# Layer 1's first norms split over VectorE and GpSimd, the first projections in more PSUM banks, and one store issued later

### Which function is being tuned?

```python
def rms_norm(x, w):
    y = x * rsqrt(mean(x * x, axis=-1) + EPS)
    return y * w

def modulate(x, norm_w, shift, scale):
    return rms_norm(x, norm_w) * (1 + scale) + shift

def channel_mixer(h, w1, w2):
    return square(relu(h @ w1)) @ w2

# layer 0: pooling mixer and latent attention, then the MLP
x = x + g1 * pool_mla(modulate(x, norm_mix_0, sh1, sc1))
x = x + g2 * channel_mixer(modulate(x, norm_mlp_0, sh2, sc2), w_mlp1_0, w_mlp2_0)
# layer 1: q, k, v of 16 heads, q and k normed by head, neighbourhood attention, then the MLP
h = modulate(x, norm_mix_1, sh1, sc1)          # the norms "c0" to "c3" of the kernel
q, k, v = split(h @ w_in_1, 3)
q, k = rms_norm(q, na_q_norm), rms_norm(k, na_k_norm)
x = x + g1 * (neighbourhood_attention(q, k, v) @ w_out_1)
x = x + g2 * channel_mixer(modulate(x, norm_mlp_1, sh2, sc2), w_mlp1_1, w_mlp2_1)
```

### What was edited?

The norms c0 to c3 are scaled on two engines: VectorE takes the even chunks (with the modulation, as before) and GpSimd the odd ones (by the inverse root alone; ScalarE then applies the modulation in the add). There are four temporaries instead of three. VectorE's part of c0 and c1 is placed between the last four evacuations of the segment two after its own; that of c2 and c3 comes after the MLP. ScalarE's add for c3 is placed in two halves behind the first two steps of the prologue. In the prologue the projections use three banks (5, 6, 4), the sums for the norms banks 1 and 2, and the values banks 3 and 7. In layer 0, `scratch(1)` moves on SyncE's queue from before the attention loop to step 6 of it.

```diff
 def a_add(name):
-    return N_ORDER if name[0] in "pc" and name != "pre" else A_ADD
+    if name[0] == "c":
+        return tuple(range(8))
+    return N_ORDER if name == "p" else A_ADD
+
+C_DVE, C_POOL = (0, 2, 4, 6), (1, 3, 5, 7)
+
+def c_slot(c):
+    return c % 2 * 2 + c // 2 % 2
...
+        ntmp[0].append(put("tmp_m3", 512))
...
         def tmp_before(name, c):
+            if name[0] == "c":
+                before = N_LIST[N_AT[name] - 1]
+                if c >= 4:
+                    return name, c - 4
+                if before[0] == "c":
+                    return before, c + 4
+                return (before, (6, 5, 7)[c]) if c < 3 else None
...
         def b7_free(eng, key):
-            i = B7_AT[key] - 1
-            if i < 0:
+            if key in ST0:
+                i = ST0.index(key)
+                if i >= 2:
+                    eng.wait_ge(l_ln.sem, l_ln.at(*ST0[i - 2][1:]))
                 return
-            p = B7[i]
+            if key in V0:
+                if key[2] >= 2:
+                    eng.wait_ge(l_vc.sem, l_vc.at(0, key[2] - 2))
+                return
+            p = B7[B7_AT[key] - 1]
...
-            return PB[5 + KQ_AT[(c, kind, j)] % 2]
+            return PB[KQ_BANK[KQ_AT[(c, kind, j)]]]
+        KQ_BANK = [(5, 6, 4)[i % 3] if i < 7 else 5 + i % 2 for i in range(len(KQS))]
...
+        def st_bank(c, kind, j):
+            return PB[1 + KQ_AT[(c, kind, j)] % 2] if c == 0 else PB[7]
+        def v_bank(grp, v):
+            return PB[3] if grp == 0 and v % 2 else PB[7]
...
+            eng.wait_ge(l_ln.sem, l_ln.at(*KQS[6]))
             scores1(0)
+            eng.wait_ge(l_vc.sem, l_vc.at(0, 7))
             scores1(1)
...
+            def norm_c(name, c):                                   # VectorE
+                x, _, n, layer, a, _, cd, _, tm, rss, _ = NORMS[name]
+                eng.wait_ge(n_rs.sem, n_rs.at(name))
+                h_done(eng, *tmp_before(name, c))
+                stt(tm[c_slot(c)][:, 0:n], x[:, c, :], MOD(layer, a, cd)[:, c:c + 1], rss[N_AT[name] % 2][:, 0:n], ALU.mult, ALU.mult).then_inc(
+                    n_t.sem, n_t.up(name, c))
...
                             t = add_x(XT[layer][:, m, c0:c0 + n], PB[4 + i % 4][:, 0:n], layer, 5, cd, m)
                             t.then_inc(m2_ev.sem, m2_ev.up(layer, i))
-                        if layer == 0 and g == 7 and si:
-                            norm("c%d" % (si - 1))
+                            if layer == 0 and g == 7 and si >= 2 and m >= 4:
+                                norm_c("c%d" % (si - 2), C_DVE[m - 4])
...
             mlp(0)
-            norm("c3")
+            for name in ("c2", "c3"):
+                for c in C_DVE:
+                    norm_c(name, c)
...
             def norm_add(name, only=None):                         # ScalarE
...
                 for c in a_add(name) if only is None else only:
+                    if name[0] == "c":
+                        scale = 1.0
+                        if c in C_DVE:
+                            eng.wait_ge(n_t.sem, n_t.at(name, c))
+                        else:
+                            eng.wait_ge(n_tg.sem, n_tg.at(name, c))
+                            scale = MOD(layer, ga, cd)[:, c:c + 1]
+                        t = act(h[:, c, :], tm[c_slot(c)][:, 0:n], AF.Identity, bias=MOD(layer, sh, cd)[:, c:c + 1], scale=scale)
+                        t.then_inc(n_ha.sem, n_ha.up(name, c))
+                        continue
...
             kq_sq(0, "k", 0)
+            norm_rs("c3")
             kq_sq(0, "q", 0)
-            norm_rs("c3")
-            norm_add("c3")
             for tb in range(4):
...
                 for task in sts:
                     kq_rs(*task[1:])
+                if tb < 2:
+                    norm_add("c3", range(4 * tb, 4 * tb + 4))
...
+            def norm_scale(name):                                  # GpSimd
+                x, _, n, _, _, _, _, _, tm, rss, _ = NORMS[name]
+                eng.wait_ge(n_rs.sem, n_rs.at(name))
+                for c in C_POOL:
+                    p = tmp_before(name, c)
+                    if p:
+                        h_done(eng, *p)
+                    mul(tm[c_slot(c)][:, 0:n], x[:, c, :], rss[N_AT[name] % 2][:, 0:n]).then_inc(n_tg.sem, n_tg.up(name, c))
...
+            norm_sq("c0")
             for tb in range(4):
-                norm_sq("c%d" % tb)
+                if tb < 3:
+                    norm_sq("c%d" % (tb + 1))
+                norm_scale("c%d" % tb)
             v_weight(1)
...
             for task in PRO:                                       # SyncE, layer 0
                 prep(task)
-            scratch(1)
             for g in range(8 * UNITS):
                 for task in tasks(g):
                     prep(task)
+                if g == 6:
+                    scratch(1)
```

More of the change, by code:

```diff
@@ L376, in emit @@
                                                           sig("mx_mm"), sig("mx_ev"))
-        a_one = sig("a_one")
+        a_one, n_tg = sig("a_one"), sig("n_tg")
         a_set, pk_mm, pk_ev, pk_ro, pv_mm, pv_eva, pv_evd = (sig("a_set"), sig("pk_mm"), sig("pk_ev"), sig("pk_ro"), sig("pv_mm"),
@@ L429, in h_done, with scaled @@
             eng.wait_ge(s.sem, s.at(name, c))
+        def scaled(eng, name):
+            if name[0] == "c":
+                eng.wait_ge(n_t.sem, n_t.at(name, C_DVE[-1]))
+                eng.wait_ge(n_tg.sem, n_tg.at(name, C_POOL[-1]))
+            else:
+                eng.wait_ge(n_t.sem, n_t.at(name, 7))
         def h_ready(eng, name):
@@ L602, in tasks1 @@
             return out
-        B7 = [t for tb in range(4) for t in PRO1[tb]]
+        ST0, V0 = [t for tb in range(4) for t in PRO1[tb] if t[0] == "st"], [t for tb in range(4) for t in PRO1[tb] if t[0] == "v"]
+        B7 = [("v", 0, 6)]
         for g_ in range(176):
@@ L624, in kq_bank, with kq_before @@
         def kq_bank(c, kind, j):
-            return PB[5 + KQ_AT[(c, kind, j)] % 2]
+            return PB[KQ_BANK[KQ_AT[(c, kind, j)]]]
+        KQ_BANK = [(5, 6, 4)[i % 3] if i < 7 else 5 + i % 2 for i in range(len(KQS))]
+        def kq_before(i):
+            mine = [k for k in range(i) if KQ_BANK[k] == KQ_BANK[i]]
+            return KQS[mine[-1]] if mine else None
+        def st_bank(c, kind, j):
+            return PB[1 + KQ_AT[(c, kind, j)] % 2] if c == 0 else PB[7]
+        def v_bank(grp, v):
+            return PB[3] if grp == 0 and v % 2 else PB[7]
         def kq_cols(kind, j):
@@ L1115, in kq_mm @@
                 if lo == 0:
-                    if i >= 2:
-                        eng.wait_ge(l_ev.sem, l_ev.at(*KQS[i - 2]))
+                    if kq_before(i):
+                        eng.wait_ge(l_ev.sem, l_ev.at(*kq_before(i)))
                     if (kind, j) == ("k", 0):
@@ L1130, in kq_ones @@
                 eng.wait_ge(l_sq.sem, l_sq.at(*key))
-                t = mm(PB[7][:, 0:n], blk_b, sqp[KQ_AT[key] % 2][:, 0:n], True, True)
+                t = mm(st_bank(*key)[:, 0:n], blk_b, sqp[KQ_AT[key] % 2][:, 0:n], True, True)
                 t.then_inc(l_ss.sem, l_ss.up(*key))
@@ L1144, in v_mm @@
                 for kc in range(8):
-                    t = mm(PB[7][0:n, a * 256:(a + 1) * 256], hT1[:, kc, t_ * 128:t_ * 128 + n], w[:, kc, :], kc == 0, kc == 7)
+                    t = mm(v_bank(grp, v)[0:n, a * 256:(a + 1) * 256], hT1[:, kc, t_ * 128:t_ * 128 + n], w[:, kc, :], kc == 0, kc == 7)
                 if a:
@@ L1194, in values1 @@
                     eng.wait_ge(l_vc.sem, l_vc.at(0, 1))
+                    eng.wait_ge(l_ev.sem, l_ev.at(*KQS[5]))
                     eng.wait_ge(l_set.sem, l_set.at("c"))
@@ L1603, in v_evac1 @@
                         eng.wait_ge(l_vst.sem, l_vst.at(*((grp, 0) if v else (grp - 1, 1))))
-                    eng.tensor_copy(out=vst, in_=PB[7]).then_inc(l_vf.sem, l_vf.up(grp, v))
+                    eng.tensor_copy(out=vst, in_=v_bank(grp, v)).then_inc(l_vf.sem, l_vf.up(grp, v))
                 for a in range(2):
@@ L1608, in v_evac1 @@
                     out = Vb[grp % 2][0:n, t_, :, :].rearrange("p a (c d) -> p a c d", c=3)[:, :, 0:3:2, :]
-                    t = eng.tensor_copy(out=out, in_=PB[7][0:n, a * 256:(a + 1) * 256].rearrange("p (a c d) -> p a c d", a=2, c=2))
+                    t = eng.tensor_copy(out=out, in_=v_bank(grp, v)[0:n, a * 256:(a + 1) * 256].rearrange("p (a c d) -> p a c d", a=2, c=2))
                 t.then_inc(l_vc.sem, l_vc.up(grp, v))
@@ L1712, in norm_rs @@
                 if i >= 2:
-                    eng.wait_ge(n_t.sem, n_t.at(N_LIST[i - 2], 7))
+                    scaled(eng, N_LIST[i - 2])
                 act(rsv, PB[bank][:, 0:n], AF.Ln, bias=eps_t[:, 0:1], scale=1.0 / D).then_inc(n_ln.sem, n_ln.up(name))
@@ L1718, in norm_add @@
             def norm_add(name, only=None):
-                _, h, n, layer, _, sh, cd, _, tm, _, _ = NORMS[name]
+                _, h, n, layer, ga, sh, cd, _, tm, _, _ = NORMS[name]
```

(4 more changed lines are left out.)

### What does the profiler show before the change?

How to read it: one execution, slowest core, us unless ns; L and a number is a source line. 1 busy time by engine, 2 the same in 40 slices (tenths; PEclk the granted TensorE clock), 3 DMA queues, 4 the chain that set the end, 5 groups by cost and what they waited for, 6 DMA issues and landing times.

```text
span 2248.5 us, 31327 instructions; the slowest of 8 cores (2242.1 to 2248.5 us)
## 1 busy us (share of the span) xinstructions
PE 1962.9 (87%) x8972; PEld 865.0 (38%) x9138; DVE 1333.0 (59%) x1919; ACT 1120.2 (50%) x1510; POOL 420.5 (19%) x390
## 2 busy tenths in 40 slices
PE   3878768999989998799999997688998888999998
PEld 1334323333333333344444443344444323444443
DVE  2575655545545535646666667467777656556656
ACT  2676656777776892431111113478778853211120
POOL 3334323422314201510000002201000004000000
PEclk8997789999999998999999998699999969999999
DMA  9634131645456242032222224314314160343233
GB/s 182 149 98 119 34 75 33 128 84 105 88 96 110 50 145 38 1 57 38 38 38 38 38 38 123 76 33 71 62 38 76 29 159 1 57 59 54 38 57 113
DMA packets 112050, 161.19 MB, mean 72 GB/s; under 512 B 14224, under 2 KB 74576, under 8 KB 110608
## 3 DMA queue, kind: packets, MB, share of 16 engines
q0 software_dynamic: 73904, 74.78, 23.4%
q1 hardware_dynamic: 37984, 84.39, 12.1%
HBM read 216.58 MB, written 17.33 MB: 104 GB/s over the span
## 4 chain that ended last, share of the span: by engine, by line
PE 73%; DVE 9%; issue 8%; ACT 7%; DMA 2%; POOL 0%; DVEq 0%; ACTq 0%; SPq 0%; another core or an unknown queue 0%; POOLq 0%
PE psum L676 73%; DVE tmp_m L1274 2%; DVE x L1274 2%; ACT E L1684 1%; DMA w<-w_ada 1%; DMA w<-w_in_q 1%; DVE tmp L1274 1%; ACT h_mlp L1685 1%; DVE KT L1274 1%; DVE rot L1274 1%; DVE w L1458 1%; DVE KTL L1274 1%; ACT sstat L1684 1%; DVE PL L1277 1%; ACT h L1685 1%
## 5 line engine op out<-in xcount | busy, mean ns | idle before, releaser
L676 PE MATMUL psum<-h_mlp,w 128*128 128x512 bf16 (+1 forms) x2193 | 499.3, 380 | 16.8 <-ACT relu L1684 12.2
L1684 ACT ACTIVATE PT<-psum 128x1024 bf16<-128x1024 f32 (+1 forms) x440 | 424.1, 988 | 139.7 <-PE psum L676 136.7
L676 PE MATMUL psum<-act,w 128*128 128x512 bf16 (+1 forms) x1759 | 384.3, 378 | 15.4 <-DVE xT L1274 13.6
L1684 ACT ACTIVATE relu<-psum 128x512 f32<-128x512 f32 (+1 forms) x224 | 131.8, 589 | 526.5 <-PE psum L676 515.8
L676 PEld LDWEIGHTS psum<-h_mlp,w 128*128 128x128 bf16 x2240 | 219.7, 99 | 271.4 <-issue 31.0
L1277 DVE TENSOR_TENSOR act<-relu 128x512 bf16<-128x512 f32 (+1 forms) x224 | 152.6, 683 | 230.8 <-ACT relu L1684 230.8
L676 PE MATMUL psum<-QT,KT 96*128 96x512 bf16 (+2 forms) x896 | 259.7, 373 | 26.6 <-issue 12.7
L676 PEld LDWEIGHTS psum<-act,w 128*128 128x128 bf16 x1792 | 176.2, 98 | 221.9 <-issue 20.0
L676 PE MATMUL psum<-PT,Vh 128*128 128x512 bf16 (+2 forms) x858 | 249.4, 370 | 2.6 <-ACT PT L1684 0.6
L1274 DVE SCALAR_TENSOR_TENSOR xT<-psum,mods,xT 128x512 f32<-128x512 f32 (+1 forms) x288 | 208.6, 733 | 49.5 <-PE psum L676 27.1
L1274 DVE SCALAR_TENSOR_TENSOR x<-psum,mods,x 128x512 f32<-128x512 f32 x216 | 160.2, 749 | 37.2 <-PE psum L676 17.8
(11 more groups left out here) (163 smaller groups left out, 2249.2 us busy)
## 6 DMA issues: line engine op xcount, KB each, us to landing
w<-w_mlp POOLq DMA_DIRECT2D x32, 1024.0 KB, 13.1
w<-w_ada POOLq DMA_DIRECT2D x24, 1024.0 KB, 11.8
x_stage<-xall SPq DMA_DIRECT2D x9, 2048.0 KB, 10.2
T<-rbt SPq DMA_DIRECT2D x16, 512.0 KB, 3.9
RA<-scr_k SPq DMA_DIRECT2D x40, 192.0 KB, 3.6
xT<-xall SPq DMA_DIRECT2D x3, 2048.0 KB, 17.8
x<-scr_x SPq DMA_DIRECT2D x3, 2048.0 KB, 26.2
RB<-scr_k SPq DMA_DIRECT2D x40, 128.0 KB, 4.3
```

The source lines that it names most:

```text
L676: return eng.matmul(out, lhsT=lhsT, rhs=rhs, start=start, stop=stop)
L1684: return eng.activation(out=out, in_=in_, func=func, scale=scale)
```

### How long did it take before?

| what | value |
|---|---|
| time, median of 3 runs | 2251.37 us |
| profiled execution: its own time | 2250.02 us |
| profiled execution: span of its slowest core (core 2) | 2248.5 us |
| spans of the eight cores | 2242.1 to 2248.5 us |
| mean granted TensorE clock by core | 0.941 to 0.945 |
| PE busy | 1962.9 us, 87% |
| DVE busy | 1333.0 us, 59% |
| ACT busy | 1120.2 us, 50% |
| POOL busy | 420.5 us, 19% |
| chain that ended last | PE 73%, DVE 9%, issue 8%, ACT 7%, DMA 2% |

### What was expected?

TensorE was taken to wait on evacuations, c3's scaling and a shared projection bank, not to set the pace. 13.6 less 4, plus 8, plus 15, about 33 us, and 3 for the store: 2251 - 36 = 2215 us, range 2202 to 2231.

### What happened to the run time?

The edit saved 1.4% of the run time.

The kernel with the change takes 2219.14 us (2218.55 to 2223.26, median of 4 runs), against 2251.37 us before: ratio 0.9861, 95% interval 0.9838 to 0.9885, so 1.4% faster. The profiled execution took 2218.55 us; its slowest core is core 6 with a span of 2216.9 us (cores 2205.6 to 2216.9 us, granted clock 0.946 to 0.954). In some executions, whatever the kernel, pairs of cores ran layer 0's attention up to 29 us longer at a lower granted clock; the experiments are therefore compared by stretches of single cores.

What follows compares the result with a forecast made beforehand.

Steps and rivals of the forecast that it cites:

- the banks and the clock behind them: Layer 1's prologue, from 1423.6 us to first scores: added banks and restored clock take perhaps 15 of 47 us.
- the norm between the evacuations: Last group of layer 0's MLP: split norm removes most of 13.6 us of TensorE waits, 4 us come back.
- the waits for c3: Before layer 1's first root: of 13 us that TensorE waits for ScalarE's scaling of c3, 8 go.
- The late store in layer 0: Start of layer 0's attention: first key loads go before the store, the 4.80 us load could be over; 3 us.
- The strongest way to a slower end: Norms c1 to c3: GpSimd slows VectorE's evacuations, serial chain with ScalarE; 33 us eaten, about 10 on top, 2261 us.

### Why the total came near, and which steps were wrong

The forecast was 2215 us, 36 us less than before, with a range of 2202 to 2231 us; the kernel took 2219.1 us, 32 us less (ratio 0.986). The direction and the total held, and so did three details: GpSimd became a chain of its own, the first square of layer 1's keys came at 1399.3 us (about 1400 had been forecast), and the first scores at 1439.2 us on the slowest core (1438, the late store not counted).

Three steps failed. The term for the banks and the clock behind them was put at 15 us and measured 6.0: it had the store of the values, from its single staging buffer, at nothing. The term for the norm between the evacuations was put at 9.6 us and measured 14.4: it counted the waits, and not the matmuls behind them that ran at a lower clock. The term for the waits for c3 was put at 8 us and measured 5.0: it laid the wait for the root to the order of c3's adds, where it came from the bank that sums and values shared, and had the wait for GpSimd too short. That the total came near is in part luck, since the errors have opposite signs.

1. *The norm between the evacuations.* Forecast: 13.6 us of waits for an evacuation removed, less 4 us that come back because VectorE now scales between them, 9.6 us. Measured: 14.4 us (36.20 to 21.76 us from c0's sums to layer 1's first projection). The two waits fell from 13.6 to 0.2 us, and one of 2.5 us before the first projection came in their place, which makes 10.9 us. The rest is mostly matmuls that ran at a lower clock behind each wait (granted 0.76 from 1380 to 1400 us) and don't any more (1.00). The 16 matmuls of the last segment's second half took 5.18 us behind a wait of 7.00 us before, and 3.19 us behind one of 0.20 us after. The failed step: the clock was counted only in the last term.

2. *The waits for c3.* Forecast: 8 of 13 us go, the 13 being a wait of 5.16 us for the first square of layer 1 and one of 7.92 us for the first root. Measured: 5.0 us (18.97 to 14.01 us from the first projection to the first values). The wait for the root went, but through the banks and not, as the prediction had it, through c3's adds: with the adds alone put back ahead of the root the stretch was still 14.01 us, and with the one bank for sums and values put back as well it was 23.19 us, with a wait of 9.0 us for the root. The wait for the first square grew from 5.16 to 6.46 us, since ScalarE's adds for c2 stand ahead of it and wait for GpSimd. With all scalings on VectorE this stretch was 11.4 us.

3. *The banks and the clock behind them.* Forecast: 15 of 47 us, on the reading that the projections go through one bank; it was the sums and the values that shared one, while the projections had two. Measured: 6.0 us by medians of cores (44.6 to 38.6 us). Overlooked was the store of the values. With two banks, the second value tile is ready while the first is still being stored from the only staging buffer. On the slowest core that store took 6.8 us to land (6.0 to 8.0 on the eight cores), where it had taken 2.4 to 3.4 us before, and VectorE stood 4.74 us for it and TensorE 4.07 us. With a second staging buffer alone the stretch was 31.8 us, and the kernel's ratio 0.9835 for 0.9861. So nearly all of the forecast was there (12.8 us by medians), and the buffer withheld half of it.

4. *The late store in layer 0.* Forecast: 3 us. Measured: 4.3 us by medians of cores, and about the same with the late store alone: the stretch to c0's sums was 1071.2 to 1072.6 us on five cores and 1074.7 us on a sixth, against 1072.8 to 1078.2 us before. Attention did not absorb it.

The main cause of the 32 us is thus two things of about equal size. The first is the place of the scalings: with VectorE's share put back in one piece behind each segment, the way from c0's sums to the first scores took 87.4 us, 13.0 more than with the change (74.4), and TensorE's waits for the evacuations were back at 7.09 and 7.45 us. Place and split are parted cleanly in the first stretch of that way: in one piece it took 36.2 us with eight chunks on VectorE (the kernel before) and 36.7 with four, between the evacuations 23.7 with eight and 21.8 with four. What isn't parted is that between the evacuations the scalings also come a segment later, when their root is ready; in one piece VectorE stood 2.5 us for it. The second is the banks: with the bank use and the order of c3's adds of before put back under the new norms, the same way took 89.8 us, 15.4 more, and with the adds alone put back 74.8 us, so the banks carry it. The late store adds about 4 us.

The split over GpSimd, which the title puts first, is no part of the gain. With all eight chunks on VectorE, between the same evacuations, the way took 70.5 us, 3.8 less than with the split; the times of whole executions spread too much to show it. The strongest way to a slower end that the prediction named, GpSimd's scalings slowing VectorE and making one serial chain, did set in, at a small price. It named the wrong instructions, though: the evacuations beside GpSimd kept their 0.74 to 0.75 us, and VectorE's scalings had a median of 1164 ns, against 742 ns where GpSimd scaled nothing. The kernel before had shown it: there four scalings beside GpSimd's squares took 4.55 us and the next four, without them, 2.74 us. The Trainium skill, SBUF — State Buffer, section "Who interferes with whom", says that a VectorE instruction with two SBUF inputs contends with a GpSimd instruction that reads SBUF, and one with a single SBUF input does not. By that rule a scaling (both tensors in SBUF) suffers and an evacuation (one in PSUM) doesn't, which is what the rows show.

The split also withheld part of the banks' gain. It kept GpSimd busy until its loads of layer 1's weights and caches went out 2 us ahead of the store of the values, instead of 19 us before the change. With all scalings on VectorE it was 19 us again, and the store landed in 3.8 to 4.9 us. That the loads slow the store is read from this pattern; no run moved the loads alone. After the change the last stretch differs from core to core with the time of that store: 36.7 and 36.8 us on the two cores where it took 5.95 us, 39.1 and 39.4 us where it took 7.4 and 8.0 us.

What stays open: why the last stretch had two lengths before, 44.6 and 47.1 us, and how all the parts that gained (all scalings on VectorE, two staging buffers) would go together; that wasn't tried.

### What carries over to other kernels?

An engine that evacuates for TensorE should get foreign work in small pieces between evacuations and late enough that its inputs are ready, not in a block behind a segment; the place gave 13 us here, and handing half of the work to GpSimd cost 4. An engine that is given work also issues its loads later: look what they then fall beside. When a hand-over is loosened with more banks, look for the next single buffer on the same path, here the staging buffer of a store, before counting the gain. And count each removed wait twice: once for itself, and once for the matmuls behind it that ran at a lower clock.

### What was not expected of the hardware?

- VectorE's scaling of 128x512 (f32, both tensors in SBUF) had a median of 742 ns where GpSimd scaled nothing, and 1164 ns with up to 1823 ns beside GpSimd's scalings; evacuations from PSUM kept 0.74 to 0.75 us beside them.
- The first store of 256 KB of values took 2.4 to 3.4 us to land where GpSimd's queue had issued its weights 19 us ahead, and 6.0 to 8.0 us where it had issued them 2 us ahead; the stores from the third on took 2.2 to 2.6 us. That the loads are the reason is not shown by a run of its own.
